# Pooling sums of the prompt first and two at a time, cache transposes in another PSUM bank, one root for four chunks of the second norm

## What was changed

- The order of the pooling chains: all four groups of the prompt first, then the four of the latents. In the query plan two chain steps are appended where one was; in the sample plan two instead of three. By the lists, 18 of the 28 chain steps fall in the query plan instead of 9.
- X 0 comes after B (0, 1), X 1 and X 2 after D (0, 1).
- The cache transposes take their PSUM bank from the set R (bank 6, that of the query norms' sums) instead of Q (banks 2, 1, 0), and stand behind the pooling projection of the same step. PS takes its pairs of banks in the order (0, 1), (2, 3).
- Second norm: squares stay per chunk. The root (Ln, then Exp) is taken once for chunks 0 to 3 and once for 4 to 7; the scaling of those chunks follows. Chunks 8 to 12 keep a root each.

```diff
-POOLS = [("p", 0), ("p", 1), ("p", 2), ("s", 0), ("s", 1), ("s", 2), ("p", 3), ("s", 3)]
+POOLS = [(kind, g) for kind in "ps" for g in range(4)]
@@ def _q_plan():
             if j < 3:
                 out.append(("Q", (j + 1, b)))
-            else:
-                out.append(("CK", b))
             if pend:
                 out.append(pend)
             pend = ("R", (j + 1, b)) if j < 3 else None
             if j == 3 or b % 2:
                 out.append(proj.pop(0))
+            if j == 3:
+                out.append(("CK", b))
             elif b == 2:
                 out.append(("MOD", 6 + j))
...
             if j == 1 and b == 3 or j >= 2:
-                out += chain[:1]
-                chain = chain[1:]
+                out += chain[:2]
+                chain = chain[2:]
@@ def _sample_plan(chain):
-    dense += pieces("B", 0, 0) + pieces("D", 0, 0) + pieces("C", 0, 0) + [("X", 0)] + pieces("B", 0, 1) + [("X", 1)] + pieces("D", 0, 1) + [("X", 2)] + pieces("C", 0, 1)
+    dense += pieces("B", 0, 0) + pieces("D", 0, 0) + pieces("C", 0, 0) + pieces("B", 0, 1) + [("X", 0)] + pieces("D", 0, 1) + [("X", 1), ("X", 2)] + pieces("C", 0, 1)
...
-        out += chain[:3]
-        chain = chain[3:]
+        out += chain[:2]
+        chain = chain[2:]
@@ def _late_plan():
+    R = lambda a, b: [("NR", (a, b))] + [("NX", k) for k in range(a, b + 1)]
...
-    ... + S(2, "BD")
-    out += [("NQ", 3)] + S(2, "AC") + [("T2", (0, 0))] + S(3, "BD") + [("U", "g11"), ("T2", (0, 1))] + S(3, "AC") + ...
+    out += S(2, "BD") + [("NQ", 3)] + R(0, 3) + S(2, "AC") + S(3, "BD") + [("U", "g11"), ("T2", (0, 0)), ("T2", (0, 1))] + S(3, "AC") + ...
...
-    ... + S(6, "BDAC") + S(7, "BDAC")
+    out += S(6, "BD") + R(4, 7) + S(6, "AC") + S(7, "BDAC") + ...
@@ banks
-                  Q=one(2, 1, 0), R=one(6), PP=one(3), PS=[(2, 3), (0, 1)], S=[(4, 5)], O1=one(7), O2=[(6, 7)],
+                  Q=one(2, 1, 0), R=one(6), PP=one(3), PS=[(0, 1), (2, 3)], S=[(4, 5)], O1=one(7), O2=[(6, 7)],
@@ pe_engine
-                b = take("Q", ("CK", k), ("ck.KT", k))
+                b = take("R", ("CK", k), ("ck.KT", k))
@@ act_engine, norm2_sq
             e.activation(out=out, in_=x_ap, func=AF.Square, scale=1.0 / 32, accum_out=st_n[0:m, c % 8:c % 8 + 1]).then_inc(*inc("n.sq", (2, c)))
-            e.wait_ge(*at("n.sq", (2, c)))
-            rsqrt(st_n[0:m, c % 8:c % 8 + 1], st_n[0:m, c % 8:c % 8 + 1], eps1[0:m, :], "n2", c)
@@ act_engine, late plan
+            if step == "NR":
+                for c in range(k[0], k[1] + 1):
+                    e.wait_ge(*at("n.sq", (2, c)))
+                m = 2 if k[0] == 12 else 128
+                st = st_n[0:m, k[0] % 8:k[1] % 8 + 1]
+                rsqrt(st, st, eps1[0:m, :], "n2", k[1])
@@ dve_engine, norm2_x and late plan
-            e.wait_ge(*at("rs", ("n2", c)))
+            e.wait_ge(*at("rs", ("n2", 3 if c < 4 else 7 if c < 8 else c)))
...
-            elif step == "NQ":
+            elif step == "NX":
```

More of the change, by code:

```diff
@@ L190, in _late_plan @@
     S = lambda oc, names: [("S" + n, oc) for n in names]
[L191 to L194, removed]
+    R = lambda a, b: [("NR", (a, b))] + [("NX", k) for k in range(a, b + 1)]
+    out = S(0, "BDAC") + S(1, "BD") + [("U", "g10")] + S(1, "AC") + [("WO", 0), ("WO", 1)] + [("U", "res%d" % t) for t in range(4, 8)] + [("NQ", 0), ("WO", 2), ("NQ", 1), ("WO", 3), ("NQ", 2)]
+    out += S(2, "BD") + [("NQ", 3)] + R(0, 3) + S(2, "AC") + S(3, "BD") + [("U", "g11"), ("T2", (0, 0)), ("T2", (0, 1))] + S(3, "AC") + [("U", "pn1"), ("T2", (0, 2)), ("WO", 4), ("T2", (0, 3)), ("WO", 5)]
+    out += S(4, "BD") + [("NQ", 4), ("WO", 6), ("NQ", 5)] + S(4, "AC") + [("WO", 7), ("NQ", 6)] + S(5, "BD") + [("U", "up0"), ("NQ", 7)] + [("U", "res%d" % t) for t in range(8, 12)] + S(5, "AC")
+    out += S(6, "BD") + R(4, 7) + S(6, "AC") + S(7, "BDAC") + [("T2", (1, i)) for i in range(4)] + [("U", "up1"), ("WO", 12), ("U", "up2"), ("WO", 8), ("NQ", 12)] + R(12, 12)
+    for k in range(8, 12):
+        out += ([("WO", k + 1)] if k < 11 else []) + [("NQ", k)] + R(k, k)
     return out
@@ L972, in act_engine @@
         for step, k in late_plan:
-            if step == "NQ":
+            if step == "NR":
[4 more added lines that the diff above has]
+                rsqrt(st, st, eps1[0:m, :], "n2", k[1])
+            elif step == "NQ":
                 if k == 12:
```

## The computation

```python
h = _modulated_norm(x, norm_mix_g, sa, ca)
p, q, k, v, gp, gn = _mixer_inputs(h, w_in, q_norm_g, k_norm_g)
na = attend(q, k, v)
pool = _pool_mixer(p, pool_w, pool_scale)
x = x + ga * _merge(pool, na, gp, gn, w_pool_proj, w_na_proj, w_o)
h = _modulated_norm(x, norm_ffn_g, sf, cf)
x = x + gf * _conv_ffn(h, w_up, ffn_conv_w, ffn_conv_b, w_down)

def _pool_mixer(p, w_pool, s_pool):        # windows 2, 4, 8, 16, one per channel group
    ...
    for gi, w in enumerate(POOL_WINDOWS):
        ...
        groups.append((seg[:, hi] - seg[:, lo]) / cnt - pf[:, :, sl])
    ...
    mixed = jnp.einsum("blgc,gcd->blgd", pooled, w_pool).reshape(B, L, D_POOL)
    return mixed * s_pool

def _merge(pool_out, na_out, gp, gn, w_pool_proj, w_na_proj, w_o):
    a = pool_out @ w_pool_proj
    b = na_out @ w_na_proj
    return (jax.nn.sigmoid(gp) * a + jax.nn.sigmoid(gn) * b) @ w_o

def _rms(x, g):
    xf = x.astype(jnp.float32)
    y = xf * lax.rsqrt(jnp.mean(xf * xf, axis=-1, keepdims=True) + EPS)
    return (y * g.astype(jnp.float32)).astype(x.dtype)
```

## Baseline

| | |
|---|---|
| median of 3 runs | 861.99 us (859.05 to 862.19) |
| profiled execution, its own time | 863.65 us |
| its span, slowest core | 862.1 us |
| span of the 8 cores | 848.7 to 862.1 us |
| TensorE busy (matmul) | 744.8 us, 86% |
| VectorE busy | 468.4 us, 54% |
| ScalarE busy | 374.3 us, 43% |
| GpSimd busy | 255.4 us, 30% |

### Its profile

One profiled execution on the slowest core, in us unless ns is written; L12 is line 12 of the kernel. 1 busy time (PEld: TensorE's weight loads), 2 busy tenths in 40 slices (PEclk: granted clock), 3 DMA queues, 4 the chain that ended last, 5 costly groups with the idle time before them and its releaser, 6 DMA issues.

```text
span 862.1 us, 14271 instructions; the slowest of 8 cores (848.7 to 862.1 us)
## 1 busy us (share of the span) xinstructions
PE 744.8 (86%) x4670; PEld 410.9 (48%) x4740; DVE 468.4 (54%) x700; ACT 374.3 (43%) x652; POOL 255.4 (30%) x256
## 2 busy tenths in 40 slices
PE   0268659997648999999988999999999999999997
PEld 0224325454413444446565645555566666544443
DVE  3034634336375665655443468988888888511111
ACT  4044544687335444442435365556566565300000
POOL 2022500061100111102634352544444443322332
PEclk9989889999778999999999999999999999999999
DMA  9977790397294499334960982783334332413111
GB/s 183 153 136 227 156 205 8 50 121 117 37 178 103 78 129 136 67 48 79 253 106 11 224 128 35 81 117 50 49 50 51 53 57 43 70 60 86 59 73 64
DMA packets 92954, 84.66 MB, mean 98 GB/s; under 512 B 7378, under 2 KB 84050, under 8 KB 92884
## 3 DMA queue, kind: packets, MB, share of 16 engines
q0 software_dynamic: 77792, 61.94, 48.4%
q1 hardware_dynamic: 15092, 21.81, 8.4%
HBM read 128.89 MB, written 10.49 MB: 162 GB/s over the span
## 4 chain that ended last, share of the span: by engine, by line
PE 69%; DMA 13%; ACT 6%; issue 5%; DVE 4%; POOL 2%; DVEq 0%; ACTq 0%; POOLq 0%; SPq 0%
PE ps L819 16%; PE ps L836 13%; PE ps L823 9%; PE ps L730 6%; DMA sb_ring<-w_in 4%; PE ps L743 3%; DMA sb_xin<-xs 3%; DMA sb_xres_p<-xp 3%; PE ps L619 2%; DMA sb_ring<-w_mod 2%; PE ps L709 2%; PE ps L782 2%; PE ps L756 2%; PE ps L694 2%; PE ps L673 1%
## 5 line engine op out<-in xcount | busy, mean ns | idle before, releaser
L1024 DVE SCALAR_TENSOR_TENSOR sb_tab<-ps,sb_cvec,sb_tab 128x510 f32<-128x510 f32 (+1 forms) x264 | 196.2, 749 | 30.8 <-ACT sb_tab L1008 11.6
L819 PE MATMUL ps<-sb_hT_p,sb_ring 128*128 128x512 bf16 x682 | 151.3, 379 | 2.2 <-DVE sb_tab L1024 1.0
L1008 ACT ACTIVATE sb_tab<-ps,sb_cvec 128x512 f32<-128x512 f32 x132 | 102.2, 777 | 94.7 <-PE ps L819 61.6
L484 POOL TENSOR_TENSOR sb_actT<-sb_tab 128x512 bf16<-128x512 f32 x66 | 84.0, 1273 | 135.8 <-ACT sb_tab L989 135.8
L836 PE MATMUL ps<-sb_ring,sb_actT 128*128 128x512 bf16 x517 | 113.4, 379 | 0.6
L819 PEld LDWEIGHTS ps<-sb_hT_p,sb_ring 128*128 128x128 bf16 x704 | 68.6, 98 | 79.4 <-issue 1.3
L823 PE MATMUL ps<-sb_hT_s,sb_ring 128*128 128x258 bf16 x704 | 81.0, 273 | 1.0 <-DVE sb_tab L1024 1.0
L836 PEld LDWEIGHTS ps<-sb_ring,sb_actT 128*128 128x128 bf16 x528 | 51.7, 98 | 62.1
L823 PEld LDWEIGHTS ps<-sb_hT_s,sb_ring 128*128 128x128 bf16 x704 | 68.3, 97 | 14.7 <-issue 1.3
L936 ACT ACTIVATE sb_PT<-ps 128x514 bf16<-128x514 f32 (+1 forms) x72 | 44.3, 615 | 59.5 <-PE ps L694 58.8
L1016 DVE TENSOR_TENSOR sb_ybuf<-ps,sb_GF 128x512 f32<-128x512 f32 x24 | 16.6, 692 | 95.6 <-PE ps L836 95.6
(11 more groups left out here) (173 smaller groups left out, 1091.2 us busy)
## 6 DMA issues: line engine op xcount, KB each, us to landing
sb_ring<-w_mod POOLq DMA_DIRECT2D x12, 1024.0 KB, 19.9
sb_ring<-w_up POOLq DMA_DIRECT2D x22, 512.0 KB, 10.0
sb_ring<-w_in POOLq DMA_DIRECT2D x18, 512.0 KB, 10.0
sb_xin<-xs SPq DMA_DIRECT2D x9, 512.0 KB, 7.8
sb_xin<-xp SPq DMA_DIRECT2D x8, 512.0 KB, 8.2
sb_xres_p<-xp POOLq DMA_DIRECT2D x8, 512.0 KB, 12.3
sb_ring<-w_down POOLq DMA_DIRECT2D x4, 1024.0 KB, 8.3
yp<-sb_ybuf SPq DMA_DIRECT2D x16, 256.0 KB, 2.0
```

What stands on the lines that cost most here:

```text
L484: e.tensor_tensor(out=dst, in0=tab[:, s, 0, :], in1=tab[:, s, 1, :], op=ALU.mult).then_inc(*inc("act.T", k))
L819: i = e.matmul(ps[:, b, :], lhsT=r[:, kc, o0:o0 + 128], rhs=hT_p[:, kc, t * 512:(t + 1) * 512], start=kc == 0, stop=kc == 7)
L1008: e.activation(out=dst, in_=src, func=AF.Identity, scale=cvc[:, ch, 1:2], bias=cvc[:, ch, 3:4]).then_inc(*inc("cv.%s0" % nm, k))
L1024: return e.scalar_tensor_tensor(out=out, in0=a, scalar=s, in1=b, op0=op0, op1=op1)
```

## On the chip

Faster: a run takes 1.4% less time than it did.

The kernel takes 850.4 us where it took 862.0; the ratio is 0.9857, with a 95% interval of 0.9826 to 0.9888. The profiled execution took 850.42 us (span 848.9 us, cores from 832.7 to 848.9 us). In some executions the cores of one die show a lower clock and take longer (after the change one of five, 921.3 us): the ratios and their intervals leave these out, the medians count them.

A forecast was written before the change was run, and what follows sets the result against it. TensorE was taken to bound the kernel nearly everywhere except the hand-over from query plan to sample plan. The terms, 9 + 5.5 + 1 - 3 + 3 + 2 = 17.5 us of gain, led to 845 us, range 838 to 853.

The forecast's parts named there:

- the clock: At the hand-over from query plan to sample plan: shorter gaps make TensorE's granted clock sag less, a gain of 3 us.
- the second norm: Late plan: five of nine ScalarE table loads of 1.28 us go, partly offset by four scalings in a row; gain 2 us.
- The term for the banks: Cache transposes no longer share banks with PS: three waits, 5.5 us together, end; the 3.6 us Q_s wait loses about 1.
- The loss by the doubled pooling steps: Query plan, third and fourth heads' rows: two 1.29 us pooling steps replace one, VectorE becomes the slower engine; loss 3 us.
- The gain on X 0: Start of the sample plan: VectorE's first merge product starts about 10 us in instead of 16; 9 of 9.5 us won.
- the hand-over: Passage from query plan to sample plan, 207 to 260 us, where TensorE idles; said to hold most of the possible gain.

## Afterwards

### Why the prediction was right, and which of its terms were not

The direction was right and the time lay in the range: 845 us forecast (838 to 853), 850.4 measured, ratio 0.9857 (0.9826 to 0.9888). The place of the gain was not. The prediction's sum of 17.5 us gave 9 us to the pooling sums, less 3 us that they cost, 6.5 us to the waits that the transposes of the cached keys made, 3 us to the clock and 2 us to the second norm. The runs show that the transposes bring more than the whole gain and that the pooling sums, as changed, bring nothing. That the time came out in the range is in part luck: terms too small and costs too small met each other.

**The main cause is the PSUM bank of the cache transposes, with their place.** With that part of the change undone (bank, place behind the pooling projection, order of the pairs of banks) the kernel is as slow as before: ratio 0.9993 (0.9972 to 1.0014). With the bank alone put into the kernel before, a change of one word, the ratio is already 0.9896 (0.9872 to 0.9919), and the stretch from the first query projection to the first latent score (the query plan) falls by 8.0 us of the 14.6 that the whole part brings. Before, three of the four projections of the latents' pooling branch (PS) took a pair of banks of which one had just been used by a transpose, and waited 1.7 to 2.0 us for ScalarE's copy of it (0.59 us long), which stands behind an exponential of a full tile (1.00 us).

**The term for the banks was mis-sized.** The prediction took the waits on the copies, 5.5 us, and 1 us of the 3.6 us wait for the last query output; beside it stood 3 us for the clock, for all parts of the change together. With the pooling sums in their old order and rate, the query plan falls from 86.0 to 71.4 us, by 14.6 us. Of these, 9.4 us are waits: 10.2 us in five waits before (3.6 for the query output, 1.7, 2.0 and 1.8 for the copies, and 1.1 of the modulation product for a bank that a PS held; the last is still there with the bank alone changed), 0.8 us in one after. Another 3.8 us is the speed of the matmuls: four PS take 11.9 us before and 8.1 after, with the same 64 matmuls. The remaining 1.4 us is not itemised; smaller groups behind the waits are slower too (8 matmuls of 256 columns took 1.1 us there instead of 0.6). A PS that came without waits took 2.0 us; of the four behind waits one took 2.0, the others 2.7, 3.5 and 3.7. The granted clock was 0.83, 0.83 and 0.66 in the three stretches of 10 us with the waits and 1.00 in the same work without them, a mix of the two levels of 1.2 and 2.4 GHz. The Trainium skill ("TensorE: Matmul & The Clock Gate", section "What's actually happening") says that "the default state is throttled, and activity releases the throttle"; this trace agrees, with up to 3.7 us against 2.0 for one projection.

**The loss by the doubled pooling steps was three times the term.** The prediction took 3 us. With only the rate undone (one pooling step at a time in the query plan and three in the sample plan, which follows it), the query plan falls from 80.1 to 71.1 us: the loss is 9.0 us. It has the same two parts. Waits for VectorE on TensorE from 200 us to the end of the plan add up to 8.9 us on the slowest core with the doubled rate (0.9, 1.9, 0.3, 1.9, 1.9 and 2.0) and to 3.7 us with the single one (1.0, 0.8 and 2.0); and two of the four PS take 3.1 and 3.4 us instead of 2.0. VectorE was 9.4 and 9.2 us busy in the two stretches of 10 us from 200 to 220, against 7.4 in both with the single rate.

**The gain on X 0 was read rightly and then cut by the next limit.** X 0 is the pooling map of the first channel group; it waited 9.5 us for a bank that VectorE's first merge product had to release. That wait is gone, and the product starts 10.3 us after the first latent score instead of 16.5, as forecast. But the sample plan (to the first latent gate) gained 6.4 us in the mean, not 9: the first bias table had been hidden under the wait for X 0 (it landed 10.8 to 21.1 us after its issue before, and no core waited for it), and six of eight cores now wait for it, 2.0 to 6.7 us. On the two cores without a wait the plan takes 146.5 and 147.2 us, 10 to 11 less than before. The table can't simply be sent earlier: with its load put ahead of 1 MB of gate weights it lands in 6.5 to 10.3 us instead of 10.8 to 22.2, the second table then makes up to 6.2 us of wait, and the plan takes 151.1 us again. In that stretch the DMA engines show no free time (their busy share is at 1.0 or above from 230 to 270 us on the core that waits 6.2). This fits a limit by the sum of the loads and not by their order; no run with fewer loads was made to show it.

**Taken together, the doubled rate loses.** It costs 9.0 us in the query plan and brings 4.7 in the sample plan (155.8 to 151.1). With the rate alone undone the kernel takes 841.8 us, a ratio of 0.9765 (0.9734 to 0.9797), which lies clear below the 0.9857 (0.9826 to 0.9888) of the whole change. The new order of the chains and the later places of X, which stayed in that run, are worth about 2 us of the sample plan (157.9 to 155.8).

**The late plan brought nothing that can be seen; the prediction had 2 us.** In the stretch from the first latent gate to the FFN nine table loads became five (the prediction had five of them go, four went), 5.1 us less on ScalarE, and with this part undone the ratio is 0.9852 (0.9832 to 0.9872) and the stretch 104.8 us against 104.7. The wait of 3.1 us for the scaled chunks is gone, and waits of 4.1 and 2.7 us behind the four scalings in a row (2.7 us of VectorE) stand in its place. The Trainium skill ("ScalarE: Activation LUTs", section "What ACT_TABLE_LOAD costs") gives about 1283 ns for a load, and the trace agrees, 1283 in the mean. The same section of the Trainium skill adds a drain of about 1380 ns; by that the four loads would have been worth an estimated 10.7 us of ScalarE. The trace shows no such gap: one load starts 0.07 us after the end of the instruction ahead of it (419.11 and 419.18), and the next instruction starts at 420.48, 0.02 us after the load.

Sum of the measured terms, in means over the cores: 14.6 (transposes, waits and clock) less 8.7 (pooling part in the query plan, its rate and order together), plus 6.4 and 0.4 is 12.7 us, where the prediction had 9.5 (waits and clock) less 3, plus 9 and 2. So the errors were 5.1 us too little for the transposes, 5.7 too little for the cost of the pooling steps, 2.6 too much for X 0 and 1.6 too much for the late plan; against each other they leave 17.5 us only 4.8 too high. The medians fell by 11.6 us. A smaller slip: the prediction has TensorE busy 98% of the time behind the hand-over, and the trace of before has it waiting for about 20 of the 600 us from 260 to 860, that is 97%.

What stays open: why the first table lands after 10.8 us on one core and after 22.2 us on another that does the same work. The waits follow the landing (none at 10.8 and 12.3 us, 6.7 us at 22.2), and no run tells what delays it.

### What to carry to other kernels

When a tile of PSUM is used for a short side job, ask who takes that bank next: give the job a bank whose next user is far off, and add to the wait the matmuls behind it, which here ran up to 1.9 times as long. Before moving work of a second engine into a stage where TensorE is nearly full, add up that engine's busy time per iteration of the stage with the work in it; here VectorE went from 74% to 93% busy in a stretch of 20 us, and the stage lost 9 us. And before counting a wait as won, look for the transfer whose landing lies inside it, for it can become the next limit, as the bias table did.

### What the runs showed of the hardware

- Waits on TensorE of 1.1 to 3.6 us cost more than they lasted: 9.4 us of them taken away shortened the stage by 14.6. The granted clock was 0.66 to 0.83 in the 10 us stretches with them and 1.00 without, and 16 matmuls of 265 columns took up to 3.7 us instead of 2.0.
- A 708 KB table load landed in 6.5 to 10.3 us when it was issued first, and in 10.8 to 22.2 us when 1 MB was issued just ahead of it, with 2 MB about 5 us behind it in both cases; the table that followed took 29.1 to 36.4 us in the first case and 24.0 to 35.1 in the second. The order of issue moved the delay from one table to the other and left the stage at 151.1 us.
- ScalarE's table loads, 1.28 us each, could be cut from nine to five in a stage without a visible effect on its length (104.7 us against 104.8).
